# Moving the key transposes behind the first gate/up product, and SwiGLU of step 0 ahead of the second pick table

### What is the reference?

```python
pg_top, g_top = lax.top_k(pg, 1)                      # one group of 8 experts for each token
pe_top, e_top = lax.top_k(jax.nn.softmax(le_sel, axis=-1), TOP_K_IN_GROUP)   # two experts in it
...
gate, up = jnp.split(jnp.einsum('nd,edf->nef', t, w_gu[gi]), 2, axis=-1)
hmid = jax.nn.silu(gate) * up * comb[:, gi, :, None].astype(t.dtype)
out = out + jnp.einsum('nef,efd->nd', hmid, w_dn[gi])
```

### Which lines change?

VectorE's stream makes SwiGLU of step 0 before it waits for the key rows and makes the second pick table; it was the other way round. TensorE's stream runs the twelve key matmuls after both halves of `gate_up(0)`, ahead of the slot weights; they stood between the halves.

```diff
--- before.py
+++ after.py
@@ -1478,9 +1478,9 @@
                                           wt[:, c, t:t + 1], ALU.is_equal, ALU.mult)
             ins.then_inc(rw_done, 1)
             overflow_table()
+            swiglu(0)
             dve.wait_ge(keys_full, 1)
             pick_step(1)
-            swiglu(0)
             dve.wait_ge(w_full, 1)
             v.tensor_copy(w_all[:, :], bS[1][:, 64:64 + QUADS]).then_inc(w_done, 1)
 
@@ -1985,14 +1985,6 @@
                 half, t = LAST[i]
                 mm(bR[i][:, :], ident[:, :], X[:, t, 512 * half:512 * half + 512], True, False)
 
-            def keys_as_rows():
-
-                pe.wait_ge(key_done, 2)
-                for c in range(2):
-                    for t in range(TT):
-                        ins = mm(bO[c][:, t * P:(t + 1) * P], slot_key[:, c, t:t + 1].to_broadcast([P, P]), ident[:, :])
-                ins.then_inc(keys_full, 1)
-
             def gate_up(n):
 
                 if n >= 1:
@@ -2024,8 +2016,6 @@
                         if n == 0 and k == 1:
                             ins.then_inc(gu_quarter, 1)
                     ins.then_inc(gu_full if half else gu_mid, 1)
-                    if n == 0 and half == 0:
-                        keys_as_rows()
                 if n == QUADS - 1:
                     for i in KEPT[2:4]:
                         kept_rows(i)
@@ -2175,6 +2165,11 @@
             pick_rows(0)
             gate_up(0)
 
+            pe.wait_ge(key_done, 2)
+            for c in range(2):
+                for t in range(TT):
+                    ins = mm(bO[c][:, t * P:(t + 1) * P], slot_key[:, c, t:t + 1].to_broadcast([P, P]), ident[:, :])
+            ins.then_inc(keys_full, 1)
             pe.wait_ge(rw_done, 1)
             for h in range(WIDE):
                 rows = slice(h * SLOTS, (h + 1) * SLOTS)
```

### What does the profiler show before the change?

One profiled execution on the slowest core, in us unless ns is written; L12 is line 12 of the kernel. 1 busy time (PEld: TensorE's weight loads), 2 busy tenths in 40 slices (PEclk: granted clock), 3 DMA queues, 4 the chain that ended last, 5 costly groups with the idle time before them and its releaser, 6 DMA issues.

```text
span 487.8 us, 7191 instructions
## 1 busy us (share of the span) xinstructions
PE 440.3 (90%) x2601; PEld 239.1 (49%) x2601; DVE 198.3 (41%) x631; ACT 105.6 (22%) x255; POOL 17.9 (4%) x49
## 2 busy tenths in 40 slices
PE   5999899999999989999999999999999949689872
PEld 5556544555566645565565636273545215153220
DVE  1400000342554556445887635455434405333135
ACT  5021402333422323323221102020201102001033
POOL 7000021000000000100000000000000000000000
PEclk9899999999999999999999999999999979979988
DMA  8999761400005904203785999799999999999933
GB/s 306 336 387 280 224 215 45 170 2 0 0 1 189 381 14 130 69 2 127 282 324 203 423 421 419 283 415 423 420 423 419 421 421 421 421 421 412 409 128 129
DMA packets 35755, 128.22 MB, mean 263 GB/s; under 512 B 10546, under 2 KB 10598, under 8 KB 25352
## 3 DMA queue, kind: packets, MB, share of 16 engines
q1 hardware_dynamic: 34576, 124.51, 65.6%
q0 software_dynamic: 608, 1.62, 0.9%
q10 hardware_dynamic: 536, 1.62, 0.9%
HBM read 124.54 MB, written 3.19 MB: 262 GB/s over the span
## 4 chain that ended last, share of the span: by engine, by line
PE 72%; DMA 12%; DVE 5%; SPq 4%; issue 3%; ACT 3%; ACTq 0%; DVEq 0%
PE bank L1677 69%; DMA gu_ring<-in_w_expert_gate_up 9%; DMA dn_ring<-in_w_expert_down 3%; SPq L553 2%; PE bank L1709 1%; PE bank L1799 1%; SPq L558 1%; SPq L566 1%; PE bank L1908 1%; DMA X<-in_x 1%; DVE r_xT L1643 1%; ACT gu_ring L863 0%; PE bank L1878 0%; ACT V L1010 0%; ACT oT L1081 0%
## 5 line engine op out<-in xcount | busy, mean ns | idle before, releaser
L1677 PE MATMUL bank<-gu_ring,r_xT 128*32 128x512 f32 (+1 forms) x544 | 81.9, 620 | 14.5 <-DMA gu_ring<-in_w_expert_gate_up 14.5
L1677 PE MATMUL bank<-r_xT,gu_ring 128*128 128x384 f32 x192 | 65.0, 497 | 1.5 <-DVE r_xT L1135 1.5
L1677 PEld LDWEIGHTS bank<-gu_ring,r_xT 128*32 128x32 f32 (+1 forms) x544 | 25.2, 120 | 62.8 <-issue 60.2
L1677 PEld LDWEIGHTS bank<-r_xT,gu_ring 128*128 128x128 f32 x192 | 36.9, 194 | 26.9 <-issue 2.8
L1677 PE MATMUL bank<-r_xs 128*128 128x512 f32 x96 | 47.3, 621 | 1.1 <-DVE X L1511 1.1
L1677 PEld LDWEIGHTS bank<-BT,r_qz 128*128 128x128 f32 x384 | 44.6, 192 | 6.2 <-issue 6.2
L1677 PE MATMUL bank<-BT,r_qz 128*128 128x128 f32 (+1 forms) x384 | 46.1, 280 | 1.0 <-DVE BT L1393 1.0
L1677 PE MATMUL bank<-r_xT,dn_ring 128*128 128x384 f32 x128 | 42.6, 486 | 0.0
L1677 PE MATMUL bank<-dn_ring,V 128*32 128x512 f32 x240 | 30.7, 616 | 7.1 <-ACT V L1010 3.3
L1511 DVE TENSOR_TENSOR X<-X,bank 128x512 f32<-128x512 f32 x42 | 28.7, 686 | 16.7 <-PE bank L1677 16.3
L1001 ACT ACTIVATE r_kT<-bank 128x256 f32<-128x256 f32 x8 | 3.1, 384 | 132.8 <-PE bank L1677 132.8
(11 more groups left out here) (366 smaller groups left out, 486.3 us busy)
## 6 DMA issues: line engine op xcount, KB each, us to landing
gu_ring<-in_w_expert_gate_up SPq DMA_DIRECT2D x55, 1024.0 KB, 14.0
dn_ring<-in_w_expert_down SPq DMA_DIRECT2D x26, 1024.0 KB, 13.8
gu_ring<-in_w_expert_gate_up SPq DMA_DIRECT2D x14, 512.0 KB, 14.5
gu_ring<-in_w_in SPq DMA_DIRECT2D x3, 2048.0 KB, 12.8
dn_ring<-in_w_in SPq DMA_DIRECT2D x2, 2048.0 KB, 19.8
gu_ring<-in_w_out SPq DMA_DIRECT2D x2, 2048.0 KB, 10.3
dn_ring<-in_w_expert_down SPq DMA_DIRECT2D x8, 512.0 KB, 14.4
gu_ring<-in_w_in SPq DMA_DIRECT2D x2, 1024.0 KB, 9.2
```

Of the source, the lines that this page charges most:

```text
L1677: return te.matmul(out, lhsT, rhs, start=start, stop=stop, **kw)
```

### What were the times without the change?

| what | value |
|---|---|
| median of three runs | 490.27 us (489.55 to 491.16) |
| the profiled execution's own time | 489.55 us |
| its span | 487.8 us |
| TensorE matmul busy | 440.3 us (90%) |
| VectorE busy | 198.3 us (41%) |
| ScalarE busy | 105.6 us (22%) |
| chain that ended last | PE 72%, DMA 12%, DVE 5%, SPq 4% |
| bytes moved, slices of 12.2 us from 280 us on | 421, 419, 283, 415, 423, 420, 423, 419 GB/s, then 412 to 421 until 451 us |

### What was predicted before the run?

TensorE's unbroken chain of waits was taken to bound the kernel: exp 265.6 + SwiGLU 3.4 + pick table 1.8 = 270.8, about 0.1 us signal, so the gather starts 2.7 us late: 493.0 us, 8 in 10 between 491.3 and 494.0.

### Faster or slower?

The kernel became slower: 492.71 us against 489.78 us before, medians of 15 runs each (489.29 to 497.67, and 487.03 to 491.59). The two medians have a ratio of 1.0060. Beside these 15, 17 more executions of the changed kernel are on record, and the median of all 32 is 494.38 us. The profiled execution after took 495.44 us with a span of 493.3 us; it is one of the longer ones, 2.7 us above the median of the 15, so its trace shows more loss than the typical run has. In it the work that is the same in both kernels up to the first gate/up product also ended 1.97 us later (the product starts at 260.27 against 258.30 us).

The account below looks back on a forecast made before the run.

Parts of the forecast that it names:

- Time and side: Whole kernel: +2.7 us, 493.0 us, 8 in 10 between 491.3 and 494.0; faster 0.05, same 0.13, slower 0.82.
- the exp and SwiGLU come earlier but bring nothing: First gate/up product: exp at 265.6 instead of 267.11, about 1.55 us earlier; SwiGLU gains nothing, the transpose awaits the gather.
- the gather starts about 2.7 us late: Gather of step 1: pick table waits for SwiGLU, ready at 270.8 plus about 0.1 us signal; TensorE idles before it.
- the delay goes through to the end: After the gather: the weight stream does not absorb the delay, starting its last long stretch as late as TensorE.
- the earlier freed weight buffers might make up for it: Weight stream: buffers freed 1.5 us sooner, pause at 305 us takes up late gather; 490.2 us; chance of same 0.13.
- the sum: Start of step 1's gather: 265.6 + 3.4 + 1.8 = 270.8, about 0.1 us for the signal; +2.7 us.

### Why was the prediction right, and which step of it missed?

**Main cause.** VectorE makes SwiGLU of step 0 ahead of the second pick table. SwiGLU has to wait for the gate/up product, the table does not, and the next thing that TensorE needs is the table: with it, it gathers the tokens of step 1 in 48 matmuls. In the trace of the changed kernel that gather started 2.46 us late. With VectorE's order put back alone, and the key matmuls left in their new place, the kernel took 489.79 us against 490.01 before (ratio 1.0001, 0.9975 to 1.0028). With the new order alone it took 494.83 us, a median of four runs (ratio 1.0131, 1.0081 to 1.018). With both it took 492.71 us (ratio 1.0078, 1.005 to 1.0105).

**Time and side: right.** The forecast was 493.0 us, in a range of 491.3 to 494.0, and slower; 492.71 us was measured, against 489.78 us before. How close the two are is in part luck, as the last paragraph of this section says.

**That the exp and SwiGLU come earlier but bring nothing: right.** The exp came 1.67 us sooner after the start of the product (7.14 us against 8.81; 1.55 was forecast). But the hidden transpose, which takes up SwiGLU's result, stands behind the gather in TensorE's order, and so does everything else on TensorE that waits for it.

**That the gather starts about 2.7 us late: right, 0.2 us too much.** It started 12.31 us after the start of the product against 9.85 before, 2.46 us later, with TensorE idle for 2.38 us.

**That the delay goes through to the end: right.** The last down weights landed 194.2 us after the first down product began, and 194.3 us before the change. The stream could not run ahead: in the slices from 280 us on, where it had 421, 419, 283 and 415 GB/s before the change, it has 327, 389, 333 and 316, since it waits for TensorE to free buffers (15.8 us for the first down product, 8.9 us before).

**That the earlier freed weight buffers might make up for it: this did not happen.** With the whole product early and VectorE's order as before, the last down weights landed 470.38 - 276.13 = 194.25 us after the first down product began, the same, and the time did not fall.

**The step that missed: the sum took the gather as long as before.** It counted the late start and no other loss. In the profiled execution the gather took 8.41 us instead of 5.62, since TensorE's granted clock fell in the idle time and was 0.50 through the first 4.9 us of the gather. This is the lower of the two levels (1.2 of 2.4 GHz). The Trainium skill, page "TensorE: Matmul & The Clock Gate", Part 1, says that an idle TensorE goes back to 1.2 GHz and that sustained work brings 2.4 GHz back. Both traces of the changed kernel agree, with 0.50 after the pause and full speed before the gather had ended; not every pause of this length was followed by the fall, as the last section shows. In these executions (495.44 and 497.63 us) the loss at the down product was 5.25 us (21.73 against 16.48 us from the start of the product) and 5.38 us (282.75 - 260.89 = 21.86), twice what was forecast. With two matmuls put into the pause, whose output nothing uses, the clock stayed at 1.00, the gather took 5.62 us again, the down product was 2.46 us late, and the kernel took 491.93 us, ratio 1.0055 (1.0029 to 1.0081).

**Why the time was right all the same, and what stays open.** The forecast of 2.7 us was for the late gather alone, and the times of the changed kernel hold more than that in some executions, so that 492.71 us lies so near to it is in part luck. The median of the 15 runs is inside the forecast range; that of all 32 executions, 494.38 us, lies above it, and that of nine more in a second comparison is 493.19 us. Two traces with the fall and two with the pause filled are few for saying that the filling kept the clock up, but the mean granted clock of whole executions supports it. Of 35 executions of the changed kernel (the 32 without the six longest, and the nine), eight had a mean clock of 0.962 to 0.964 and took 495.44 to 497.63 us; the two with the slow gather are among them. No execution of the kernel before had less than 0.968, and none of the 24 with a filled pause less than 0.971. The 20 of the changed kernel with 0.972 or more took 489.29 to 494.69 us, and the other seven 493.52 to 495.69 us. It fits that the clock falls at this pause in some executions and not in others, but a trace of one without the fall was not had, and the clock is not the only source of the spread. How much the fall costs on average is not settled either: the ratios without a filled pause, 1.0078 and 1.0082, and those with it, 1.0057 and 1.0055, have intervals that overlap.

### What carries over to other kernels?

An engine that works off its list in order should first make what its consumer needs first, and above all not put work that must wait in front of work that could be done during that wait. Bringing a result forward is worth nothing where its consumer stands behind something else in its own order; look at what that consumer is waiting for. When a change opens a pause of TensorE, count the work behind the pause at the lower clock as a second possible price, beside the pause itself.

### What did the runs show of the hardware that was not expected?

A pause of 2.38 us was followed by a clock of 0.50 and a gather of 8.41 us, but a longer pause of 4.06 us (the key matmuls back, VectorE's new order) by a gather of only 7.25 us: in that trace the clock was 1.00 through the pause and 0.55 in the 3.5 us behind it. In these traces the cost of the fall did not grow with the pause.

A pause of one length was followed by the fall in some traces and not in others. Near the end of the kernel TensorE waits for the last down weights, and six of the seven traces have the same pause of 2.53 to 2.57 us there. In four of them (the kernel before, the second trace of the whole change, and either part of it put back) the clock then fell to 0.50, and the 16 matmul records behind the pause took 3.06 to 3.54 us. In the other two, with the first pause filled by four or by two matmuls, the clock stayed at 1.00 and the same records took 1.92 us:

```profile
469.22 3.06 PE L1677 MATMUL bank<-dn_ring,V 128*32 128x512 f32 x16 [2.53 <-DMA dn_ring<-in_w_expert_down]
```

```profile
473.23 1.92 PE L1677 MATMUL bank<-dn_ring,V 128*32 128x512 f32 x16 [2.55 <-DMA dn_ring<-in_w_expert_down]
```

The first line is of the kernel before, the second of the kernel with two matmuls in the first pause. In the seventh, the first trace of the whole change, the pause was 1.01 us and the records took 1.92 us at 1.00. What decides between the two, no run here shows.

So the tail, from the landing of the last down weights to the end of the span, came in two lengths whatever the change: 18.5 to 18.7 us in the four traces with the fall (before the change: 487.8 - 469.08), and 17.1 us in the three without it (first trace of the whole change: 493.3 - 476.20). It blurs by 1.6 us the comparison of two single executions.
